# First input blocks ahead of the weights, later first projection units, row sums of the mixing matrix moved to the gate stage

### Which function is being tuned?

```python
h = rms_norm(x, norm_g)
q, k, v, z_a, u, vb, z_b, g_a, g_b = split(h @ w_in)
lam = exp(sum(lam_q1 * lam_k1)) - exp(sum(lam_q2 * lam_k2)) + lam_init
o = diff_attention(q, k, v, lam, slopes)          # 8 heads, two score maps each, causal, ALiBi
y_a = rms_norm(o, subln_g) * (1 - lam_init) * silu(z_a)
vn = layer_norm(gelu(vb), ln_g, ln_b)
mixed = einsum('gts,bcsgd->bctgd', w_s * tri, vn) + b_s
y_b = gelu(u) * mixed * silu(z_b)
x = x + (sigmoid(g_a) * (y_a @ w_a) + sigmoid(g_b) * (y_b @ w_b)) @ w_out
y = rms_norm(x, final_g)
```

### What does the change do?

- On SyncE's queue the broadcast of the norm's vector (`gbc`) goes ahead of `ident`; `sgc` and `lamv` move from block 1 to block 10 (`sgc` gets a semaphore of its own).
- GpSimd issues the first pair's weights only when x3 has landed.
- The units of the first head are reordered (`first_units`), none is started before block 10, and from there up to 8 quanta per block are worked off instead of 6.
- VectorE's two products for lambda move into the block loop (i = 24).
- The row-sum matmuls and the eight operations on `c3` move behind the last attention step, with PSUM banks from the rotating table, where they are the first two entries.

```diff
 def first_units():
-    return [u for i in range(4) for u in (i, 8 + i, 12 + i)] + [u for i in range(4, 8) for u in (i, 12 + i)]
+    out = []
+    for i in range(4):
+        out += [i, 8 + i] + ([12 + i - 1] if i else [])
+    return out + [15] + [u for i in range(4, 8) for u in (i, 12 + i)]
...
 def first_schedule():
-    done, out = 0, []
+    units, done, out = first_units(), 0, []
     for t in range(NB):
         groups = max(0, (t - 2) // 4)
-        ready = 24 * min(groups, 4) + 16 * max(0, groups - 4)
-        done = min(done + 6, ready)
+        ready = 0
+        while ready < NPROJ and (units[ready] % 4 + 4 * (4 <= units[ready] < 8 or units[ready] >= 16)) < groups:
+            ready += 1
+        if t >= 10:
+            done = min(done + 8, 8 * ready)
         out.append(done)
...
-    units = [("vb", hf, s) for hf in range(2) for s in range(NOWN)]
+    units = [("rw", hf) for hf in range(2)]
+    units += [("vb", hf, s) for hf in range(2) for s in range(NOWN)]
...
                 if t == 1:
+                    e.dma_start(out=gbc[:], in_=ng_d[:].partition_broadcast(128)).then_inc(s_gbc, 16)
                     e.dma_start(out=ident[:], in_=ident_d[:, :]).then_inc(s_const, 16)
-                    e.dma_start(out=sgc[:], in_=sgc_d[:, :]).then_inc(s_const, 16)
-                    e.dma_start(out=gbc[:], in_=ng_d[:].partition_broadcast(128)).then_inc(s_gbc, 16)
+                if t == NX:
+                    e.dma_start(out=sgc[:], in_=sgc_d[:, :]).then_inc(s_sgc, 16)
                     e.dma_start(out=lamv[:], in_=lam_d[:].partition_broadcast(128)).then_inc(s_lamv, 16)
-                if t == NX:
...
             v_ones(0)
+            e.wait_ge(s_x[3], 16)
             pair_weights(0)
...
                 if n == 0:
                     e.wait_ge(s_vones, 2)
-                    e.wait_ge(s_c3, 1)
...
-            e.wait_ge(s_wsb, 1)
-            e.wait_ge(s_pev, NPROJ // 2)
-            e.wait_ge(s_pea, NPROJ // 2)
-            for hf in range(2):
-                mm = e.matmul(bank(4 + hf), lhsT=ones[:], rhs=wsb[:, 4 * hf:4 * hf + 4, :], start=True, stop=True)
-            mm.then_inc(s_rw, 1)
             qk(0)
...
             e.wait_ge(s_exp, NSTEPS)
             e.wait_ge(s_pev, evicted(NH - 1, NPROJ - 1))
+            e.wait_ge(s_wsb, 1)
+            for hf in range(2):
+                b = ready(("rw", hf))
+                e.matmul(bank(b), lhsT=ones[:], rhs=wsb[:, 4 * hf:4 * hf + 4, :], start=True, stop=True
+                         ).then_inc(s_full[b], 1)
...
-            e.wait_ge(s_rw, 1)
-            for g in range(8):
-                ins = e.scalar_tensor_tensor(out=c3[:, g, :], in0=bank(4 + g // 4)[:, g % 4 * 128:(g % 4 + 1) * 128],
-                                             scalar=lnb[:, g:g + 1], in1=c3[:, g, :], op0=ALU.mult, op1=ALU.add)
-            ins.then_inc(s_c3, 1)
...
+            for hf in range(2):
+                b, used = USE[("rw", hf)]
+                e.wait_ge(s_full[b], used + 1)
+                for g in range(4 * hf, 4 * hf + 4):
+                    ins = e.scalar_tensor_tensor(out=c3[:, g, :], in0=bank(b)[:, g % 4 * 128:(g % 4 + 1) * 128],
+                                                 scalar=lnb[:, g:g + 1], in1=c3[:, g, :], op0=ALU.mult, op1=ALU.add)
+                ins.then_inc(s_empty[b], 1)
             for hf in range(2):
                 for s in range(NOWN):
                     c1 = 2 * s + hf
                     emptied(e, ("vb", hf, s))
```

More of the change, by code:

```diff
@@ L222, in build_nc @@
         epsc = sbuf(es, "epsc", [128, 1], F32)
+        ones = sbuf(es, "ones", [128, 128], BF16)
         with es1:
@@ L246, in build_nc @@
             tri01 = sbuf(es1, "tri01", [128, 128], F32)
-            ones = sbuf(es1, "ones", [128, 128], BF16)
             trim = sbuf(es1, "trim", [128, 128], BF16)
@@ L271, in build_nc @@
         s_lamv = semaphore("s_lamv")
+        s_sgc = semaphore("s_sgc")
         s_gbc = semaphore("s_gbc")
@@ L307, in build_nc @@
         s_wsb = semaphore("s_wsb")
-        s_rw = semaphore("s_rw")
-        s_c3 = semaphore("s_c3")
         s_vbs = semaphore("s_vbs")
@@ L580, in pv @@
                     mm.then_inc(s_pv, 1)
-            e.wait_ge(s_const, 32)
+            e.wait_ge(s_const, 16)
             sched = first_schedule()
@@ L911, in dve_program @@
                     evict(i - 3)
+                if i == 24:
+                    e.wait_ge(s_lamv, 16)
+                    e.scalar_tensor_tensor(out=junkp[:, 0:64], in0=lamv[:, 0:64], scalar=1.0, in1=lamv[:, 64:128], op0=ALU.mult,
+                                           op1=ALU.mult, accum_out=lamw[:, 0:1]).then_inc(s_lamp, 1)
+                    e.wait_ge(s_lamp, 1)
+                    e.scalar_tensor_tensor(out=junkp[:, 0:64], in0=lamv[:, 128:192], scalar=1.0, in1=lamv[:, 192:256],
+                                           op0=ALU.mult, op1=ALU.mult, accum_out=lamw[:, 1:2]).then_inc(s_lamp, 1)
                 units = sched[i - 4] // 8 if i >= 4 else 0
@@ L922, in dve_program @@
             e.wait_ge(s_hta, NOWN)
[L924 to L929, removed]
             e.wait_ge(s_lame, 1)
@@ L932, in dve_program @@
             then_next(e.tensor_scalar(out=neglam[:], in0=lamw[:, 4:5], scalar1=-LAM_INIT, scalar2=None, op0=ALU.add))
-            e.wait_ge(s_const, 32)
+            e.wait_ge(s_sgc, 16)
             then_next(e.tensor_scalar(out=sgc[:], in0=sgc[:], scalar1=1.0 - LAM_INIT, scalar2=None, op0=ALU.mult))
```

### Where does the old version spend its time?

The page is one execution under the profiler, slowest core; times in us unless marked ns, Lnnn a source line. Parts: engine busy times, 40 slices in busy tenths (PEclk is TensorE's granted clock), DMA queues, the critical chain, the costliest instruction groups (busy, mean ns, idle before and its releaser), DMA issues.

```text
span 1347.1 us, 27386 instructions; the slowest of 8 cores (1341.0 to 1347.1 us)
## 1 busy us (share of the span) xinstructions
PE 1223.0 (91%) x9768; PEld 683.3 (51%) x9886; DVE 564.3 (42%) x1041; ACT 733.7 (54%) x1285; POOL 131.3 (10%) x184
## 2 busy tenths in 40 slices
PE   1687999999999999899888978999999999999997
PEld 1454566566566556456464543444555444444443
DVE  3583223323323421433435456940347522233367
ACT  4575777777777777778665576333333211111143
POOL 0001001002001001101011141001000001101000
PEclk9898999999999999999999976999999999999999
DMA  9843000003000000300000072223326204174024
GB/s 212 253 143 48 2 2 2 2 2 48 2 1 2 1 1 8 43 1 2 1 2 1 1 92 35 32 32 44 50 68 124 48 0 63 45 144 63 1 79 172
DMA packets 64194, 63.06 MB, mean 47 GB/s; under 512 B 2880, under 2 KB 53440, under 8 KB 64064
## 3 DMA queue, kind: packets, MB, share of 16 engines
q0 software_dynamic: 49920, 25.17, 14.8%
q1 hardware_dynamic: 14144, 36.13, 8.3%
HBM read 78.07 MB, written 8.39 MB: 64 GB/s over the span
## 4 chain that ended last, share of the span: by engine, by line
PE 79%; ACT 8%; issue 5%; DMA 4%; DVE 3%; POOL 1%; ACTq 0%; DVEq 0%; POOLq 0%
PE psall L624 29%; PE psall L558 12%; PE psall L519 11%; PE psall L525 9%; PE psall L542 8%; ACT sb_P L756 7%; PE psall L635 4%; PE psall L686 4%; DMA sb_wV<-w_in 4%; POOL sb_P L475 1%; DVE sb_KT L861 1%; PE psall L651 1%; PE psall L661 1%; PE psall L491 1%; DVE sb_fo L871 0%
## 5 line engine op out<-in xcount | busy, mean ns | idle before, releaser
L756 ACT ACTIVATE sb_P<-psall,sb_bias 128x256 bf16<-128x256 f32 (+4 forms) x850 | 520.1, 662 | 196.7 <-PE psall L542 192.8
L558 PE MATMUL psall<-sb_V,sb_P 128*128 128x130 bf16 x3192 | 279.2, 223 | 50.3 <-ACT sb_P L756 30.9
L624 PE MATMUL psall<-sb_hT_own,sb_wh 128*128 128x512 bf16 x1252 | 292.3, 379 | 1.5
L558 PEld LDWEIGHTS psall<-sb_V,sb_P 128*128 128x128 bf16 x3192 | 207.3, 98 | 133.1 <-issue 94.8
L624 PEld LDWEIGHTS psall<-sb_hT_own,sb_wh 128*128 128x128 bf16 x1280 | 123.3, 98 | 139.9
L542 PE MATMUL psall<-sb_QT,sb_KT 64*128 64x512 bf16 (+3 forms) x1060 | 181.8, 341 | 2.8 <-issue 1.3
L783 ACT ACTIVATE sb_tA<-psall 128x512 bf16<-128x512 f32 x96 | 57.3, 597 | 219.4 <-PE psall L624 219.3
L475 POOL TENSOR_TENSOR sb_P<-sb_P,sb_trim 128x256 bf16<-128x256 bf16 x128 | 88.0, 688 | 617.6 <-ACT sb_P L756 617.6
L864 DVE CAST sb_V<-psall 128x512 bf16<-128x512 f32 x58 | 40.1, 692 | 163.0 <-PE psall L525 163.0
L542 PEld LDWEIGHTS psall<-sb_QT,sb_KT 64*128 64x128 bf16 x1060 | 50.8, 93 | 88.3 <-issue 46.9
L861 DVE CAST sb_KT<-psall 128x512 bf16<-128x512 f32 x62 | 42.8, 690 | 113.1 <-PE psall L519 96.6
(11 more groups left out here) (119 smaller groups left out, 1009.6 us busy)
## 6 DMA issues: line engine op xcount, KB each, us to landing
sb_xt<-x SPq DMA_DIRECT2D x32, 512.0 KB, 14.9
sb_wh<-w_in POOLq DMA_DIRECT2D x24, 512.0 KB, 11.4
sb_o_n<-x SPq DMA_DIRECT2D x8, 512.0 KB, 10.3
sb_YA<-x SPq DMA_DIRECT2D x8, 512.0 KB, 11.0
out<-sb_o_n SPq DMA_DIRECT2D x16, 256.0 KB, 2.1
out<-sb_YA SPq DMA_DIRECT2D x16, 256.0 KB, 2.2
sb_wK<-w_in POOLq DMA_DIRECT2D x4, 512.0 KB, 6.9
sb_wQ<-w_in POOLq DMA_DIRECT2D x4, 512.0 KB, 9.5
```

The costliest lines, as they stand in the source:

```text
L558: mm = e.matmul(reg, lhsT=P[n % NP][:, m, i * 128:(i + 1) * 128], rhs=V[p % 2][:, NOWN * which + j, :], start=first, stop=False, skip_grou ...
L624: mm = e.matmul(bank(b), lhsT=wt[:, dc, c4 * 128:(c4 + 1) * 128], rhs=srcT[:, dc, tg * 512:(tg + 1) * 512], start=(dc == 0), stop=(dc == 7))
L756: ex = e.activation(out=P[n % NP][:, :, a:b], in_=S[:, :, a:b], func=AF.Exp, scale=0.125, bias=bias[:, col:col + 1])
```

### How long did it take before?

| | before |
|---|---|
| median of 3 runs | 1347.58 us (1346.91 to 1348.31) |
| profiled execution | 1348.22 us, span of its slowest core 1347.1 us |
| PE busy | 1223.0 us, 91% |
| ACT busy | 733.7 us, 54% |
| DVE busy | 564.3 us, 42% |
| POOL busy | 131.3 us, 10% |

### Did it help?

The kernel needs nearly the same time, 0.3% less.

| | before | after |
|---|---|---|
| median of 10 runs | 1348.57 us | 1345.18 us |
| ratio, 95% interval | | 0.997 (0.9961 to 0.9979) |
| span of the slowest core | 1347.1 us (core 2) | 1343.3 us (core 7) |
| first PV matmul (attention's P times V), same core as the span | 114.0 us (core 2) | 111.1 us (core 7) |
| first transpose, core 2 | 19.5 us | 14.0 us |

The change gains 0.3%, about 4 us, where 14 were forecast. In some executions of this and other kernels a group of cores ran slower, at a lower clock; the ratios leave these out, a median can include them.

A forecast was written before the change was run, and what follows sets the result against it. PE at about half rate in the first 110 us, waiting for normalized blocks and wV with DMA saturated, was taken as the bound; 10 + 5.5 - 1, about 14 us less, gave 1334 us, range 1327 to 1341.

The forecast's parts named there:

- Row sums and lambda out of the gap before attention, 5.5 us less 1: Between projections and attention only eviction, QK and first exp stay, about 2.5 us: 5.5 us saved, about 1 us back at the gate stage.
- Earlier first blocks, 5 to 8 us: At the start, loading x0 to x3 and the norm's vector alone lets normalized blocks start 5 to 8 us sooner.
- Projections finished at 96 instead of 106 us: First stage: fourteen blocks instead of eight transposed before wV is needed, so projections end about 10 us earlier.
- a landing of wV at 56 to 60 us: Weights start some 9 us later and again need 48.6 us or slightly less, so wV lands at 56 to 60.
- 37 us of nearly solid TensorE work: After wV: 128 of 160 quanta (28.7 us) and 17 blocks' transposes (7.7 us), some 37 us.
- the weights' issues: First pair's weights, behind x0 to x3, start some 9 us later, at about 12 us.
- The way to the other side that was named: Weights land at 70 instead of 57, projections end about 110, 5.5 us given back: about 1350 us; slower by over 0.2%: 0.03.

### Why was the prediction wrong?

**The main cause.** GpSimd's wait for the fourth block of x (x3) ahead of the first pair's weights took back what the later schedule gives. With that one wait removed from the changed kernel it took 0.9888 of the time before instead of 0.997: 15 us gained instead of 4. That this run gained about the 14 us of the forecast is luck: wV, the last of the three weights, landed at 52.1 us there and 43.2 us of work followed its first use at 53.9, where the forecast had a landing at 59 and 37 us behind it. In the table a unit is one of the 20 pieces of the first head's projections; "later units" are the changed kernel's order, none before block 10 of x.

| ratio to the kernel before; row sums moved and the norm's vector ahead in all | units as before | later units |
|---|---|---|
| weights at once | 0.9955 (0.9939 to 0.9971) | 0.9888 (0.9868 to 0.9908) |
| weights after x3 | 0.9969 (0.9941 to 0.9997) | 0.997 (0.9961 to 0.9979) |

**Row sums and lambda out of the gap before attention, 5.5 us less 1.** Right. The gap from the last projection to the first PV matmul (attention's product with V) fell from 8.4 to 3.3 us (what is left was put at 2.5), and moved alone this gave 0.9964, or 5 us. This is as much as the whole measured gain. The 1 us of cost did not show: everything behind the first PV lasted 1231.1 to 1234.4 us on the eight cores before and 1231.9 to 1232.7 after.

**Earlier first blocks, 5 to 8 us.** Right as a local fact (first transpose at 14.0 instead of 19.5 us on core 2) and worth little under the old schedule. With the norm's vector ahead, the row sums moved, the weights at once and the units as before, the kernel took 0.9955, while the row sums' move alone took 0.9964. TensorE stood 11.9 us in front of wV there. What the earlier blocks are worth beside the later schedule stays open: no run has that schedule without them.

**Projections finished at 96 instead of 106 us.** This is the step that failed: a landing of wV at 56 to 60 us, and 37 us of nearly solid TensorE work behind it. The projections finished at 106.9 us on core 2 (105.7 before).

1. The landing of wV. It was 61.9 us on core 2 and 63.2 on the slowest core. On these two cores the weights' issues began not at about 12 us but at 14.5 to 15.0, that of wV came third, at 16.4 to 16.9 us, and from it the transfer took 45.5 to 46.3 us, nearly the 48.6 of before.
2. What follows wV. It took 45.0 us (61.9 to 106.9), not 37, and this was not the stall's doing in the main. With the weights issued at once, and no wait for them, the same stretch took 43.2 us on core 2, with x held back 43.2 us too. TensorE's own work was priced well: it was busy for 37.7 of the 43.2 us. The work was not solid. Near the end the schedule has no unit ready between some transposes, and TensorE waits for the next normalized block, 4.8 us in four waits, with VectorE busy for 9.12 and ScalarE for 9.55 of 10 us at 82 to 92 us. These waits were put at nothing.
3. The clock took the smaller rest. In the changed kernel TensorE was busy for 40.1 us in this stretch instead of 37.7. The granted clock was 0.83 at 62 to 72 us, after TensorE had stood for wV, and 1.00 at the same time with the weights issued at once. What the lower clock costs shows after the wait for wQ: with a granted clock of 0.50 (1.2 GHz) the eight matmuls of a unit took 3.57 us, against 1.89 at 1.00 (2.4 GHz).

The forecast's 96 less its 37 us means a landing at 59 us. From there to what was measured it is 3 us of landing and 8 us of what follows, some 6 of them without any stall; that makes the 11 us between 96 and 107.

The forecast also had no term for wQ, which shares the queue. It landed 33.8 us after its issue, block 11 wants it, and TensorE stood 6.2 us there before it stood 4.2 at wV. This wait is not on the chain that ended last, which starts with wV; it shows that the slack of six blocks, from the wV unit at block 8 to that at block 14, was used up by a landing 10 us later.

**The way to the other side that was named** (weights too late behind more blocks) was the right mechanism, and it happened at half strength: wV at 62 instead of 70 us, enough to cancel 10 us, not to make the kernel slower, as the 5.5 us of the row sums were not given back. No gain or a loss was given a chance of 0.07 in all; the mechanism should have moved the centre.

**Why the weights' landing is not a constant.** The weights and x share the DMA packet for packet. In the kernel before, at 14 to 34 us on core 2, both queues moved 1465 packets, x 4.59 MB and the weights 0.74 MB. In the changed kernel, at 34 to 54 us, it was 1432 and 1431 packets, 5.21 and 0.72 MB. This agrees with the Trainium skill, "DMA: Bandwidth & Descriptors", section "Queues, rings and completion order", by which each DMA engine takes turns between its queues a packet at a time. The packet of the Trainium skill is a bundle of descriptors; no run here shows whether it is what the profile counts as one. While x has work queued, the weights get half the packets and a seventh or an eighth of the bytes, whether they are issued at 3.5 or at 16.4 us. When TensorE stands and x's ten buffers are full, x pauses and the weights speed up: with late weights and the old schedule wV took 36.5 us on core 2, and with x held back altogether 10.6 to 17.3 us, at the price of 23 us without a block on core 2 and a ratio of 1.0009. That feedback explains why late weights with the old schedule (0.9969) cost no more than with the new one (0.997).

### What carries over to other kernels?

Two queues that feed one stage have to be judged together: list for each transfer when it is wanted and when it will land beside the others, and start the one with small packets first. A later want of the slow transfer and an earlier start of the fast one are not to be added up when the same edit also delays the slow one. When a stall is removed, the work of the engine that stood is only part of what follows: look also for places where it has nothing ready and waits for the engines that feed it. Here these waits took 4.8 us beside 37.7 us of work, with or without the stall. A run that has the stretch without the stall gives its true length.

### What was not expected of the hardware?

- The two DMA queues moved equal packet counts to within one over 20 us (1465 and 1465; 1432 and 1431) although a packet of the x queue carries 3.1 KB on average (4.59 MB / 1465) and one of the weights 0.5 KB (0.74 MB / 1465).
- The same three weight tiles of 512 KB were in 41.3 to 46.4 us after the last one's issue beside x in the changed kernel, and 10.6 to 17.3 us with x held back, on eight cores.
- With the weights alone in the DMA the engines showed a share of 0.88 at 77 GB/s (core 2, 20 to 30 us), against 1.06 at 298 GB/s with x beside them at 40 to 52 us of the changed kernel: a full share is no measure of bytes.
